# Alternating heads in the sample products, row tiles for small products, and two layers written out

## The chip, the cores and the metric

The kernel runs on one core of one Trainium2 chip. The metric is the device time of one execution in microseconds (us); lower is better. A core has a matrix engine (TensorE, PE in the profile, with its weight loads listed as PEld), a vector engine (VectorE, DVE), a scalar engine (ScalarE, ACT), a general engine (GpSimd, POOL) and a queue engine (SyncE, SP). They run their own instruction streams and meet at semaphores. Data lies in SBUF (128 partitions); TensorE writes to PSUM, in banks of 512 fp32 columns.

## The reference

One step of a two-layer recurrent decoder, on 512 prompt tokens of one sequence and 8 sample sequences of 4 tokens each, so 544 token columns in all. The core of a layer:

```python
h = _rmsnorm(x, P['norm_mix'])
u = h @ P['w_in']                       # one projection, columns split among three branches and the gates
o_a = rwkv7(...)                        # 8 heads x 64, state [value, key], low-rank decay, rate and gate
ob  = retention(...)                    # 4 heads x 128
oc  = hgrn2(...)                        # 4 heads x 128
p = jnp.einsum('btcw,cwd->btcd', o, P['w_branch'])
m = jnp.sum(sigmoid(gates) * p, axis=2)
x = x + m @ P['w_out']
h2 = _rmsnorm(x, P['norm_ffn'])
gt, up = jnp.split(h2 @ P['w_ffn_in'], 2, axis=-1)
x = x + (jax.nn.silu(gt) * up) @ P['w_ffn_out']
```

Everything is fp32. A final RMSNorm gives y, and each branch also returns its new states, for the prompt and for each sample. The model width is 1024, the feed-forward width 2816.

## The kernel before, in words

**Layout.** Channels lie on partitions, tokens on columns. X holds the residual as 8 tiles of 128 x 544. Each large product is made of three fp32r products (high weights with high rows, high with low, low with high), in two column halves of 272 (`three_products`, L672). Weights come by DMA on SP's queue into a ring of four buffers; POOL splits each half tile into a high and a low part (`split_columns`, L511: one copy at L519, one subtraction at L521); TensorE takes it from there.

**Layers and stages.** Every engine has its own program. Each loops over the two layers in a hardware loop on a register `l` (L416, L545, L741, L1198, L1593). A layer has these sections: the rank projections ("lora"), a first group of projections, four stages (one per group of 128 channels of each branch), the merge of the branches, the output projection, and the two feed-forward products. On TensorE the four stages are written out in Python; on the other engines the first three are a loop and the last one is written out. Semaphore values that depend on `l` are worked out in registers before the wait.

**Within a stage** TensorE's instructions stand in an order written by hand. Small products of the branches alternate with pieces of large projections, put there with `fill(a, b)` (L777; one step is 6 passes of 272 columns). Small products take turns in two PSUM tensors Q0 and Q1, each with two banks; `wait_free` waits until the one before was taken out, `filled` gives it to the engine that takes it out.

The parts that the change touches, in the order of a stage:

- *Rank products* (L768 to L770): `square` makes "zw" and "za" with 128-row weights of which only 64 rows are nonzero, then "zg". They use Q0, Q1, Q0, so "zg" waits until ScalarE has taken "zw" out (L1225). An fp32 product is two passes on the array, so each of these is four passes.
- *Sample products* of the RWKV branch: "XT" (L924 to L928) and the last part of "A_out" (L948 to L952). For each of the two heads (partitions 0 to 63 and 64 to 127) and each of the 8 samples there is one product of a 64 x 64 state with 4 columns, that is 32 passes. Head 0's eight come first, then head 1's. Both heads write one PSUM bank, on different partitions. All other products of this branch go through `heads` (L734), which does head 0 and head 1 in turn.
- *Sample key-values* (L973 to L979) for the branches B and C: two products of 32 rows (the 32 sample tokens) with 512 columns each, into the two banks of one PSUM tensor. The left operand is a transposed key (KTK), taken out by ScalarE (`key_tokens`, L1345); the right one is the values repeated per sample and masked (VMB), made by POOL (`sample_values`, L558) from values that ScalarE took out (`values`, L1242).
- In branch C the order is `key_values` (L964), `sample_key_values`, then `output` (L981), which waits until VectorE has chained four states (`states`, L1805).

**The end of a layer.** The second half of the last product fills four PSUM tensors. VectorE adds them to X (`add_to_x`, L1937), ScalarE squares each tile (L1152), VectorE sums the squares (`add_square`, L1525). TensorE takes the mean (`norm`, L719), ScalarE makes the inverse root, and VectorE scales. For the next layer's rank projections ScalarE and VectorE also make a high and a low part of X without the norm (`plain_rows` L1176, `plain_low` L1533), SP loads the two weight tiles, and POOL splits them (`rank_halves`, L535). Being inside the loop, this happens after the last layer too, where nothing uses it. After the loop VectorE makes the 8 tiles of y (L2008), and SP stores them with one DMA of 2176 KB once all are there (L491).

Of the kernel before, what the change touches and what calls it, by code (L numbers as in the profile page):

```python
# [28 lines left out]
ACT = mybir.ActivationFunctionType  # L29
# [146 lines left out]
def trunk(nc, A, OUT, XD):  # L176
    with ExitStack() as ctx:
# [33 lines left out]
        LPAR = sb("LPAR", DEPTH + 1, 2 * KD + 2)  # L211
# [83 lines left out]
        ATT, KTK, SS, VMB, OSB, OSQ = ({n: carve(w) for n in "BC"} for w in (TOK, 5 * P, 4 * P, DEC_B * P, TOK, TOK))  # L295
# [95 lines left out]
        def _(sp):  # L391
            sp.dma_start(PAR[:], A["par"]).then_inc(par_loaded, 16)
            for dst, n in ((X, "x"), (K["mean128"], "mean128"), (K["eps"], "eps"), (LPAR[:, 0:DEPTH], "lpar"), (SHINL, "shinl")):
                sp.dma_start(dst[:], A[n]).then_inc(first_loaded, 16)
# [21 lines left out]
            with sp.Fori(0, DEPTH) as l:  # L416
# [68 lines left out]
                for t in range(2):  # L485
                    load(l + 1, "lora", 0, f"t{t}", A["w_lora"][bass.ds(l * (2 - 2 * DEPTH) + (2 * DEPTH - 2 + t), 1)])
# [4 lines left out]
            sp.wait_ge(h_ready, (DEPTH + 1) * KD)  # L491
            sp.dma_start(OUT["y"], H[:]).then_inc(out_sems["y"], 16)
# [4 lines left out]
            sp.wait_ge(out_sems["y"], 16)  # L497
# [5 lines left out]
        def _(pool):  # L503
# [41 lines left out]
            with pool.Fori(0, DEPTH) as l:  # L545
# [8 lines left out]
                def stage(j, last):  # L554
# [101 lines left out]
                rank_halves(l + 1)  # L656
# [3 lines left out]
        def _(pe):  # L660
# [80 lines left out]
            with pe.Fori(0, DEPTH) as l:  # L741
# [19 lines left out]
                def stage(j, last):  # L761
                    ph, turn = ("last", 0) if last else ("stage", j)
                    it = pe.snap(l * STAGES + j)
# [4 lines left out]
                    square(l, ph, turn, "zw", LWJ[:, 0], TW)  # L768
                    square(l, ph, turn, "za", LWJ[:, 1], TW)
# [178 lines left out]
                    for h in range(2):  # L948
                        q = slice(HD * h, HD * h + HD)
                        for s in range(DEC_B):  # L950
# [185 lines left out]
        def _(act):  # L1136
# [61 lines left out]
            with act.Fori(0, DEPTH) as l:  # L1198
# [282 lines left out]
                for k in range(4, KD):  # L1481
                    plain_rows(k)
# [683 lines left out]
```

## Time and profile before

| | |
|---|---|
| median of three timed runs | 2654.09 us (2652.81 to 2654.24) |
| the profiled execution, its own time | 2649.46 us |
| its span (first to last instruction) | 2647.8 us |
| TensorE matmul busy | 2541.5 us, 96% |
| VectorE, ScalarE, GpSimd busy | 1341.4, 704.2, 1387.8 us |
| mean granted TensorE clock | 0.990 |

A duration of one pass on TensorE includes its way through the array, and passes overlap; what a pass costs is the distance between starts. Times in the rows are counted from the span's start.

### The profile page before, as it was taken

The numbers are of one execution on the slowest core, as the hardware profiler recorded it, in microseconds if no ns is written. First come the engines' busy times: TensorE is split into PE (matmuls) and PEld (weight loads), VectorE is DVE, ScalarE is ACT, GpSimd is POOL, SyncE is SP. The second block draws the span as 40 slices with busy tenths as digits, with TensorE's granted clock in tenths as the row PEclk, the third lists the DMA queues.
The fourth block names the chain that finished last, engine by engine and source line by source line (L and its number), as shares of the span: only waits on it lengthen the run. The fifth ranks groups of instructions, "written<-read, shape, count | busy, mean of one in ns | idle before, by whom it ended". The sixth has DMA issues, their size and how long they took to land.

```text
span 2647.8 us, 63674 instructions
## 1 busy us (share of the span) xinstructions
PE 2541.5 (96%) x24404; PEld 2420.5 (91%) x24404; DVE 1341.4 (51%) x1928; ACT 704.2 (27%) x1250; POOL 1387.8 (52%) x1187
## 2 busy tenths in 40 slices
PE   6999999999999999999999999999999999999996
PEld 6889899899899999999888998998988999999996
DVE  7535446356356633346664463463563565333465
ACT  4323223223232211112342232232231422111122
POOL 6446355255356655556662552553544566555564
PEclk9999999999999999999999999999999999999998
DMA  5222122122136322212421221221312453222122
GB/s 189 64 67 90 45 85 91 38 95 70 46 123 208 104 88 87 87 58 85 130 76 45 91 81 38 95 72 42 107 54 80 131 181 100 87 89 87 58 83 95
DMA packets 84534, 234.37 MB, mean 89 GB/s; under 512 B 12176, under 2 KB 16032, under 8 KB 83312
## 3 DMA queue, kind: packets, MB, share of 16 engines
q1 hardware_dynamic: 61488, 179.29, 22.3%
q10 hardware_dynamic: 19296, 39.66, 4.2%
q0 software_dynamic: 3552, 12.56, 1.4%
q8 instruction: 152, 2.49, 0.4%
q14 instruction: 46, 0.38, 0.0%
HBM read 199.48 MB, written 31.98 MB: 87 GB/s over the span
## 4 chain that ended last, share of the span: by engine, by line
PE 79%; DVE 8%; PEld 4%; ACT 3%; issue 3%; POOL 1%; DMA 1%; DVEq 0%; SPq 0%; ACTq 0%; PEldq 0%; POOLq 0%
PE psP L676 44%; PE psQ L676 15%; PE psQ L738 8%; PEld psP L676 3%; PE psQ L1004 2%; PE psQ L731 2%; PEld psQ L676 1%; PE psQ L977 1%; PE psP L994 1%; PE psP L738 1%; DVE BIG L1762 1%; PE psP L988 1%; PE psQ L969 1%; ACT BIG L1220 1%; DVE BIG L1638 1%
## 5 line engine op out<-in xcount | busy, mean ns | idle before, releaser
L519 POOL TENSOR_SCALAR WS<-W 128x512 fp32r<-128x512 f32 (+1 forms) x396 | 301.8, 762 | 685.5 <-PEq L670 389.5
L676 PE MATMUL psP<-HH,WS 128*128 128x272 f32 x2400 | 525.7, 304 | 12.9 <-DVE HL L1556 6.8
L676 PE MATMUL psP<-BIGR 128*128 128x272 f32 x3360 | 468.3, 290 | 6.6 <-PE psQ L676 3.6
L676 PEld LDWEIGHTS psP<-BIGR 128*128 128x128 f32 x3360 | 437.3, 189 | 11.6 <-issue 8.6
L676 PE MATMUL psP<-HH,WR 128*128 128x272 f32 x2144 | 446.8, 290 | 0.0
L676 PE MATMUL psP<-HL,WS 128*128 128x272 f32 x2144 | 446.6, 290 | 0.0
L521 POOL TENSOR_TENSOR WR<-W,WS 128x512 fp32r<-128x512 f32 x284 | 401.1, 1412 | 23.7
L676 PEld LDWEIGHTS psP<-HH,WS 128*128 128x128 f32 x2400 | 375.8, 190 | 32.1 <-issue 14.3
L676 PE MATMUL psQ<-BIGR,WS 128*128 128x272 f32 x2848 | 388.7, 288 | 1.5 <-DVE BIGR L1556 1.4
L676 PEld LDWEIGHTS psQ<-BIGR,WS 128*128 128x128 f32 x2848 | 367.9, 188 | 3.1 <-DVE BIGR L1556 2.9
L676 PEld LDWEIGHTS psP<-HL,WS 128*128 128x128 f32 x2144 | 340.9, 191 | 0.0
L676 PEld LDWEIGHTS psP<-HH,WR 128*128 128x128 f32 x2144 | 339.2, 191 | 0.0
L738 PE MATMUL psQ<-BIG 64*64 64x64 f32 (+1 forms) x4864 | 237.6, 234 | 34.6 <-DVE BIG L1762 18.1
L738 PEld LDWEIGHTS psQ<-BIG 64*64 64x64 f32 x4864 | 185.6, 134 | 80.1 <-issue 65.2
L521 POOL TENSOR_TENSOR BIGR<-W,BIGR 128x512 fp32r<-128x512 f32 (+1 forms) x128 | 233.9, 1828 | 10.7
L519 POOL TENSOR_SCALAR BIGR<-W 128x512 fp32r<-128x512 f32 (+1 forms) x128 | 104.1, 813 | 232.9 <-PEq L670 148.3
L521 POOL TENSOR_TENSOR WS<-W,WS 128x512 fp32r<-128x512 f32 (+1 forms) x112 | 214.7, 1917 | 9.3
L1556 DVE TENSOR_TENSOR UBR<-BIG,BIGR 128x544 fp32r<-128x544 f32 x88 | 128.2, 1459 | 115.3 <-ACT BIGR L1191 114.9
L676 PE MATMUL psP<-BIGR,WS 128*128 128x272 f32 x608 | 117.6, 297 | 22.7 <-POOL WR L521 17.6
L1191 ACT ACTIVATE BIGR<-BIG 128x544 fp32r (+1 forms) x112 | 71.4, 656 | 210.6 <-PE psQ L676 207.1
L1220 ACT ACTIVATE BIG<-psQ 128x192 f32<-128x192 f32 (+4 forms) x184 | 50.7, 276 | 248.4 <-PE psQ L738 239.0
L676 PEld LDWEIGHTS psP<-BIGR,WS 128*128 128x128 f32 x608 | 94.2, 196 | 23.1 <-POOL WR L521 17.6
(297 smaller groups left out, 3344.9 us busy)
## 6 DMA issues: line engine op xcount, KB each, us to landing
W<-in_w_stage SPq DMA_DIRECT2D x88, 512.0 KB, 3.6
W<-in_w_f SPq DMA_DIRECT2D x88, 512.0 KB, 3.6
W<-in_w_gate SPq DMA_DIRECT2D x48, 512.0 KB, 4.0
W<-in_w_f SPq DMA_DIRECT2D x88, 256.0 KB, 2.6
gates_waiting<-GB ACTq DMA_DIRECT2D x48, 272.0 KB, 4.0
W<-in_w_br SPq DMA_DIRECT2D x48, 256.0 KB, 2.7
BIG<-gates_waiting ACTq DMA_DIRECT2D x36, 272.0 KB, 3.9
W<-in_w_out SPq DMA_DIRECT2D x16, 512.0 KB, 3.6
```

The costliest lines, as they stand in the source:

```text
L519: pool.tensor_scalar(high, src, 1.0, 0.0, ALU.mult, ALU.add).then_inc(high_part[q], 1)
L521: pool.tensor_tensor(low, src, high, ALU.subtract).then_inc(split[q], 1)
L676: mm = pe.matmul(out[:, a, 0:HT], a_, x_[:, a * HT:(a + 1) * HT], start=(first and n == 0), stop=(last and n == 2))
L731: mm = pe.matmul(b[:, a, 0:HT], weights, src[:, a * HT:(a + 1) * HT], start=True, stop=True)
L738: mm = pe.matmul(out[q], a[q], b[q], start=start, stop=stop, skip_group_check=True)
L969: mm = pe.matmul(b[:, 0, c * P:(c + 1) * P], KTK[n][:, c * P:(c + 1) * P], vt[:, c * P:(c + 1) * P], start=True, stop=True)
L977: mm = pe.matmul(b[:, a], KTK[n][0:DEC, SEQ:SEQ + P], VMB[n][0:DEC, a * 512:(a + 1) * 512], start=True, stop=True)
L988: pe.matmul(o, vt[:, c * P:(c + 1) * P], ATT[n][:, c * P:(c + 1) * P], start=True, stop=(c == 0))
L1004: mm = pe.matmul(b[:, 0, c * P:(c + 1) * P], KS[:, c * P:(c + 1) * P], q[:, c * P:(c + 1) * P], start=True, stop=True)
L1191: act.activation(v, src, ACT.Copy).then_inc(rows_high, 1)
L1220: act.activation(dst, src, kw.pop("func", ACT.Copy), **kw).then_inc(emptyof(ph, use), 1)
L1556: tt(v, src, high, ALU.subtract).then_inc(rows_split, 1)
```

## The change

1. All five engines' loops over the layers become Python loops, so both layers are written out, and `l` is a number and no register.
2. In "XT" and "A_out" the loop over samples is outside and the loop over heads inside.
3. "zw" and "za" become one function: four products of 64 rows, on partitions 0 to 63 and 64 to 127 in turn, after waiting for both banks.
4. The two sample key-value products stand on partitions 0 to 31 and 32 to 63. ScalarE takes out two more copies of 32 x 128 per branch and stage (values, keys), and VMB is 64 partitions x 512 in place of 32 x 1024.
5. After the last layer nothing is prepared for a next one. In the last half of both layers the adds and the sums of squares alternate. y is stored by four DMAs of two tiles, behind the stores of the shift states, each as soon as its tiles are there.

```diff
-            with sp.Fori(0, DEPTH) as l:
+            for l in range(DEPTH):
...
-                for t in range(2):
-                    load(l + 1, "lora", 0, f"t{t}", A["w_lora"][bass.ds(l * (2 - 2 * DEPTH) + (2 * DEPTH - 2 + t), 1)])
+                for t in range(2) if l < DEPTH - 1 else ():
+                    load(l + 1, "lora", 0, f"t{t}", A["w_lora"][2 * l + 2 + t:2 * l + 3 + t])
...
-            sp.wait_ge(h_ready, (DEPTH + 1) * KD)
-            sp.dma_start(OUT["y"], H[:]).then_inc(out_sems["y"], 16)
             sp.wait_ge(S["shout"], DEPTH * STAGES)
             sp.dma_start(OUT["sh"], SHOUT[:]).then_inc(out_sems["sh"], 16)
             sp.wait_ge(lr_up, DEPTH)
             sp.dma_start(OUT["shl"], SHOUTL[:]).then_inc(out_sems["shl"], 16)
-            sp.wait_ge(out_sems["y"], 16)
+            for k in range(0, KD, 2):
+                sp.wait_ge(h_ready, DEPTH * KD + k + 2)
+                sp.dma_start(OUT["y"][:, k:k + 2], H[:, k:k + 2]).then_inc(out_sems["y"], 16)
+            sp.wait_ge(out_sems["y"], 16 * KD // 2)
...
-                        pool.tensor_tensor(blocks(VMB[n][0:DEC], P), bc(v[0:DEC, SEQ:SEQ + P], 1, DEC_B),
-                                           bc(K["maskd"][0:DEC], 2, P), ALU.mult).then_inc(S[f"{n}_vm"], 1)
+                        pool.tensor_tensor(blocks(VMB[n][0:2 * DEC], P), bc(v[0:2 * DEC, SEQ:SEQ + P], 1, DEC_B // 2),
+                                           bc(K["maskd"][0:2 * DEC], 2, P), ALU.mult).then_inc(S[f"{n}_vm"], 1)
...
-                rank_halves(l + 1)
+                if l < DEPTH - 1:
+                    rank_halves(l + 1)
...
+                    def pair_ranks():
+                        banks = [wait_free(pe, l, ph, turn, use) for use in ("zw", "za")]
+                        for a in range(2):
+                            for n, b in enumerate(banks):
+                                q = slice(HD * n, HD * n + HD)
+                                mm = pe.matmul(b[:, a, 0:HT], LWJ[q, n], TW[q, a * HT:(a + 1) * HT], start=True, stop=True)
+                                if a:
+                                    mm.then_inc(fullof(ph, ("zw", "za")[n]), 1)
...
-                    square(l, ph, turn, "zw", LWJ[:, 0], TW)
-                    square(l, ph, turn, "za", LWJ[:, 1], TW)
+                    pair_ranks()
                     square(l, ph, turn, "zg", LWJ[:, 2], TG)
...
-                    for h in range(2):
-                        q = slice(HD * h, HD * h + HD)
-                        for s in range(DEC_B):
+                    for s in range(DEC_B):
+                        for h in range(2):
+                            q = slice(HD * h, HD * h + HD)
                             mm = pe.matmul(b[q, 0, 4 * s:4 * s + 4], SD[q, HD * s:HD * s + HD], WQ[0][q, 8, 4 * s:4 * s + 4],
                                            start=True, stop=True, skip_group_check=True)
...
                         for a in range(2):
-                            mm = pe.matmul(b[:, a], KTK[n][0:DEC, SEQ:SEQ + P], VMB[n][0:DEC, a * 512:(a + 1) * 512],
+                            q = slice(DEC * a, DEC * a + DEC)
+                            mm = pe.matmul(b[:, a], KTK[n][q, SEQ:SEQ + P], VMB[n][q],
                                            start=True, stop=True)
...
                         act.activation(U_[:, 3 * TOK:3 * TOK + SEQ], b[:, 0], ACT.Copy)
+                        act.activation(U_[DEC:2 * DEC, 3 * TOK + SEQ:3 * TOK + SEQ + P], b[0:DEC, 1, 0:P], ACT.Copy)
                         taken(f"{n}_vt", U_[0:DEC, 3 * TOK + SEQ:3 * TOK + SEQ + P], b[0:DEC, 1, 0:P])
...
+                        act.activation(KTK[n][DEC:2 * DEC, SEQ:SEQ + P], b[0:DEC, 1, 0:P], ACT.Copy, **scale)
                         taken(f"{n}_kt", KTK[n][0:DEC, SEQ:SEQ + P], b[0:DEC, 1, 0:P], **scale)
...
-                layer_params(l + 1)
+                if l < DEPTH - 1:
+                    layer_params(l + 1)
                 for k in range(4):
                     low_rows(1, k + 1)
-                    plain_low(l + 1, k)
+                    if l < DEPTH - 1:
+                        plain_low(l + 1, k)
                     add_square(2 * l + 2, k, k % 2)
...
-                add_outputs(1)
+                add_output(1, 0)
                 for k in range(4, KD):
+                    if k < KD - 1:
+                        add_output(1, k - 3)
                     add_square(2 * l + 2, k, k % 2)
-                for k in range(4, KD):
+                for k in range(4, KD) if l < DEPTH - 1 else ():
                     plain_low(l + 1, k)
```

## Rows read from the trace of the kernel before

**Rows 1.** The page, busy time and share of the span by engine.

```profile
PE 2541.5 (96%) x24404; PEld 2420.5 (91%) x24404; DVE 1341.4 (51%) x1928; ACT 704.2 (27%) x1250; POOL 1387.8 (52%) x1187
```

**Rows 2.** Waits of weight loads: total us, times, longest us.

```profile
PEld psQ L738 <- issue: 65.2, 219, 1.2
```

**Rows 3.** Timeline of PE, sample products: start, us from first start to last end.

```profile
157.75 0.41 PE L676 MATMUL psP<-HH,WR 128*128 128x272 f32 x2
158.09 1.82 PE L927 MATMUL psQ<-BIG,SD 64*64 64x4 f32 x32
...
163.38 1.94 PE L738 MATMUL psQ<-BIG 64*64 64x512 f32 x8
165.15 0.40 PE L738 MATMUL psP<-BIG 64*64 64x64 f32 x8
165.38 1.77 PE L951 MATMUL psP<-BIG,SD 64*64 64x4 f32 x32
```

**Rows 4.** Timeline of PE, sample key-values of branch B.

```profile
184.88 1.98 PE L977 MATMUL psQ<-BIG 32*128 32x512 f32 x4
186.79 0.38 PE L1004 MATMUL psQ<-BIG 128*128 128x128 f32 x1
```

**Rows 5.** Timeline of PE, key-values and output of branch C.

```profile
224.47 1.05 PE L969 MATMUL psQ<-UC,BIG 128*128 128x128 f32 x8
...
227.36 0.71 PE L988 MATMUL psP<-BIG,UC 128*128 128x128 f32 x4
```

**Rows 6.** Timeline of DVE in the same stretch.

```profile
225.88 1.12 DVE L1812 SCALAR_TENSOR_TENSOR BIG<-BIG,psQ 128x128 f32<-128x128 f32 x3
```

**Rows 7.** Timeline of ACT in the same stretch.

```profile
223.29 0.25 ACT L1220 ACTIVATE BIG<-psQ 32x128 f32<-32x128 f32 x1
```

**Rows 8.** Timeline of PE, rank products of the first stage.

```profile
62.73 2.00 PE L731 MATMUL psQ<-TW,LWJ 128*128 128x272 f32 x8
64.61 1.18 PE L731 MATMUL psQ<-TG,LWJ 128*128 128x272 f32 x4
```

**Rows 9.** Timeline of ACT there.

```profile
63.84 0.72 ACT L1148 ACTIVATE BIG<-psQ,PJ 128x544 f32<-128x544 f32 x1 [2.18 <-PE psQ L731]
```

**Rows 10.** The layer loop's line on PE's sequencer: duration ns min/median/max.

```profile
L741 PEldq COMPARE_BRANCH  x2: 67/2091/4115, 1315.5 to 2622.9; - x2
```

**Rows 11.** One line of semaphore waits on PE's sequencer: duration ns min/median/max.

```profile
L374 PEldq ALU_OP  x666: 32/32/36, 35.1 to 2236.2; - x167
```

**Rows 12.** Timeline of PE between the layers.

```profile
1320.02 1.27 PE L676 MATMUL psP<-BIGR,WS 128*128 128x272 f32 x4 [5.04 <-issue]
...
1328.89 1.08 PE L724 MATMUL psQ<-UC,c_mean 128*128 128x272 f32 x4
```

**Rows 13.** Timeline of DVE between the layers.

```profile
1316.39 5.66 DVE L1531 TENSOR_TENSOR UC<-UC 128x544 f32<-128x544 f32 x4 [0.31 <-DVE X L1940]
```

**Rows 14.** Timeline of DVE behind the last product.

```profile
2620.20 0.72 DVE L1940 TENSOR_TENSOR X<-X,psP 128x544 f32<-128x544 f32 x1 [1.14 <-PE psP L676]
...
2623.85 5.62 DVE L1531 TENSOR_TENSOR UC<-UC 128x544 f32<-128x544 f32 x4 [0.31 <-DVE X L1940]
```

**Rows 15.** All sums of squares: duration ns min/median/max.

```profile
L1531 DVE TENSOR_TENSOR UC<-UC x40: 708/837/1778, 12.0 to 2627.8; 128x544 f32<-128x544 f32 x40
```

**Rows 16.** DMA issues: count, size, median us from issue to landing.

```profile
out_ret_s<-BIG ACTq DMA_DIRECT2D x8, 512.0 KB, 2.6
...
out_y<-H SPq DMA_DIRECT2D x1, 2176.0 KB, 6.6
```

**Rows 17.** Stretches: length, busy us by engine, granted clock (PEclk), DMA share, GB/s.

```profile
592.40:595.80 3.40, 3.40 (x16) 3.38 (x15) 0.00 (x0) 2.14 (x4) 0.00 (x0) 0.50 0.00 0
1320.00:1326.20 6.20, 6.18 (x27) 6.19 (x28) 4.80 (x6) 3.81 (x5) 1.65 (x2) 0.50 0.07 25
1899.70:1903.00 3.30, 3.30 (x16) 3.30 (x16) 0.00 (x0) 2.63 (x4) 0.00 (x0) 0.50 0.00 0
2622.50:2629.50 7.00, 0.00 (x0) 0.00 (x0) 6.44 (x7) 3.53 (x7) 5.57 (x5) 0.80 0.00 1
```

More of the change, by code:

```diff
@@ L294, in trunk @@
         at[0] = AR_AT
-        ATT, KTK, SS, VMB, OSB, OSQ = ({n: carve(w) for n in "BC"} for w in (TOK, 5 * P, 4 * P, DEC_B * P, TOK, TOK))
+        ATT, KTK, SS, VMB, OSB, OSQ = ({n: carve(w) for n in "BC"} for w in (TOK, 5 * P, 4 * P, 4 * P, TOK, TOK))
         SS = {n: v.rearrange("p (a b) -> p a b", b=P) for n, v in SS.items()}
@@ L392, in _ @@
             sp.dma_start(PAR[:], A["par"]).then_inc(par_loaded, 16)
-            for dst, n in ((X, "x"), (K["mean128"], "mean128"), (K["eps"], "eps"), (LPAR[:, 0:DEPTH], "lpar"), (SHINL, "shinl")):
+            for dst, n in ((X, "x"), (K["mean128"], "mean128"), (K["eps"], "eps"), (LPAR, "lpar"), (SHINL, "shinl")):
                 sp.dma_start(dst[:], A[n]).then_inc(first_loaded, 16)
@@ L544, in _ @@
             pool.sem_inc(pool_go, 1)
-            with pool.Fori(0, DEPTH) as l:
+            for l in range(DEPTH):
                 for half in range(2):
@@ L739, in heads @@
                 return mm
-            with pe.Fori(0, DEPTH) as l:
+            for l in range(DEPTH):
                 for half in range(2):
@@ L947, in stage @@
                     heads(o, TK[:, 3, 8], AK[:, 8, HD:2 * HD], False, False)
-                    for h in range(2):
-                        q = slice(HD * h, HD * h + HD)
-                        for s in range(DEC_B):
+                    for s in range(DEC_B):
+                        for h in range(2):
+                            q = slice(HD * h, HD * h + HD)
                             mm = pe.matmul(ob[q, 1, 4 * s:4 * s + 4], SD[q, HD * s:HD * s + HD], AR[q, 8, 1, 4 * s:4 * s + 4],
@@ L1196, in high_h @@
                     high(HH[:, k], NT[k % 2])
-            with act.Fori(0, DEPTH) as l:
+            for l in range(DEPTH):
                 norm(l, "norm1")
@@ L1591, in shift @@
                 return dve.tensor_copy(last[:, :, 1:1 + DEC_B], up[:, 0:n, 1 + SEQ + 4:UPW:5])
-            with dve.Fori(0, DEPTH) as l:
+            for l in range(DEPTH):
                 norm(l, LP[:, 0:KD], ROWS["H1"], HL1, l * 16 + 16)
@@ L1979, in _, with add_output @@
                 gated(FF_T // 2 - 1, True)
-                def add_outputs(half):
-                    for o in range(4):
-                        add_to_x("ffn2", half, f"o{o}", 4 * half + o)
+                def add_output(half, o):
+                    add_to_x("ffn2", half, f"o{o}", 4 * half + o)
                 dve.sem_inc(dve_go, 1)
@@ L1989, in _ @@
                 low_rows(1, 0, (0,))
-                add_outputs(0)
+                for o in range(4):
+                    add_output(0, o)
                 low_rows(1, 0, (1,))
                 clear_sum()
-                layer_params(l + 1)
+                if l < DEPTH - 1:
+                    layer_params(l + 1)
                 for k in range(4):
                     low_rows(1, k + 1)
-                    plain_low(l + 1, k)
+                    if l < DEPTH - 1:
+                        plain_low(l + 1, k)
                     add_square(2 * l + 2, k, k % 2)
@@ L2000, in _ @@
                     low_rows(1, i)
-                add_outputs(1)
+                add_output(1, 0)
                 for k in range(4, KD):
+                    if k < KD - 1:
+                        add_output(1, k - 3)
                     add_square(2 * l + 2, k, k % 2)
-                for k in range(4, KD):
+                for k in range(4, KD) if l < DEPTH - 1 else ():
                     plain_low(l + 1, k)
```

11 lines of the change are left out of this document (5 added, 6 removed).

## The prediction, written before the result was known

> **What bounds the kernel now.** I read the page first: matmuls keep TensorE busy for 96% of the span, every other engine for about half or less [rows 1]. So a microsecond that TensorE no longer needs is a microsecond of time, unless its next instruction then waits for another engine. The list of waits is the second view: the longest sum in the stages is 219 short gaps of its sequencer that no other engine ends [rows 2], so there TensorE mostly sets the pace. The third view is the timeline around each edited line, to see who comes next. The fourth is the two ends of a layer, where TensorE is idle.
>
> **Sample products (8 stages, two places).** XT is 32 passes in 1.82 us, A_out 32 passes in 1.77 us [rows 3], so about 0.055 us a pass although a pass streams 4 columns. Right before A_out `heads` alternates the two heads: 8 passes of 64 columns, and the next work starts 0.23 us later [rows 3], 0.029 us a pass. With the same order I take 0.029 for the sample passes: 32 x (0.055 - 0.029) = 0.83 us at most; the first pass and the way out of the array stay, so I take 0.69 each. That is 16 x 0.69 = 11.0 us. Bounds: 0 (no overlap) and 16 x 0.83 = 13.3. What follows is triggered by TensorE (fills, then ScalarE's copy), so it moves along.
>
> `heads` writes both halves into one PSUM bank, as the sample products do, and its passes overlap all the same [rows 3]. [...] I go by the rows.
>
> **Sample key-values, branch B.** Four passes take 1.91 us until the next product starts [rows 4]. On two row tiles two passes can run beside each other. The trace has no pair of tiles that share all 128 array columns; the nearest row is 8 passes of 512 columns that alternate row halves with column halves, 1.77 us until the next product, 0.22 us a pass [rows 3], against 0.48 here. So I take half of the streaming, 4 x 0.22 = 0.88, less a little for the start: 0.86 us x 8 = 6.9. Bounds: 0 and 8 x 1.0.
>
> **Sample key-values, branch C.** The output product starts at 227.36, and the state chain of VectorE that it waits for ends at 225.88 + 1.12 = 227.00 [rows 5, 6]. That chain starts from the key-values before, not from the sample key-values. TensorE would finish these 0.9 us earlier and wait 0.9 us longer: 0.
>
> **What this needs from others.** ScalarE makes four more copies of 0.25 us a stage [rows 7]. The tightest place is branch C's keys: the copy ends at 223.54, the key-values start at 224.47 [rows 5, 7], behind three fill steps, so 0.9 us covers 0.25: 0. Were that cover gone, it would be 0.25 x 8 = 2.0. POOL's mask product gets half as many columns per partition; POOL is off the path here.
>
> **Rank products.** Eight passes start at 62.73, and zg starts at 64.61 [rows 8]. In between ScalarE takes zw out from 63.84 to 64.56, having waited for TensorE [rows 9], and zg starts 0.05 us behind that. If the two row tiles overlap, zw and za both end where zw alone ends now, ScalarE starts at the same time, and zg too: TensorE saves 0.9 us and waits 0.9 us longer. Gain 0. The change of tile size costs about 0.1 (two full passes start at 157.75 and cost 0.24 together, the 64-row ones start at 158.09 [rows 3]): I book -0.1 x 8 = -0.8. If they don't overlap, zw is full after six passes in place of four, 2 x 0.235 later: -(0.47 + 0.1) x 8 = -4.6. Both ends stay in the range.
>
> **Both layers written out.** TensorE's jump back to the loop's head took 4.12 us [rows 10]; it is idle for 5.04 us, and then the clock is at 0.50 (1.2 GHz) for about 6.2 us [rows 12, 17], half of which, 3.1 us, is lost. Up to the mean of squares at 1328.89 stand 48 passes: 8.87 us, or 5.8 at the full clock. TensorE stopped at 1314.98; with 0.4 for what is left to issue they would run from 1315.4 to 1321.2. The mean of squares then needs VectorE's sums, which end at 1316.39 + 5.66 = 1322.05 now [rows 13] and about 0.5 earlier with the adds and sums alternating, since VectorE is the engine that is busy there. So this product moves from 1328.89 to about 1321.8: 7.1 us; bounds 6.5 and 7.7. The store of the second half of X waits for the last add, now some 2.5 us later; its reader stands behind this mean and four tiles of the norm, so 0. Waits on a register cost an instruction of 0.032 us (666 at one line [rows 11]). They count only where the sequencer isn't ahead: at most one in each of the 219 gaps [rows 2], 7.0 us; I take a third, 2.4. Other engines' registers are hidden behind TensorE: 0.
>
> **The end.** The four adds start at 2620.20, 0.72 us each; the four sums take 5.62 us and end at 2629.47 [rows 14], with POOL busy for 5.57 of 7.0 us there [rows 17], splitting weights that nobody uses. The shortest sum takes 0.708 [rows 15]. I take POOL as what stretches the others: 8 operations of 0.72 and 7 gaps of 0.15 end at 2627.0, 2.5 us earlier. The product, inverse root and scaling behind stay as they are. The store of y is 2176 KB and 6.6 us [rows 16]; with four stores only the last 544 KB come after the last tile. A 512 KB store takes 2.6 us [rows 16]; the one before it may still be under way, so I take 3.3 saved of the 4.0. Sum 5.8; bounds 3.3 (sums not faster) and 7.9 (full saving, and a mean of squares that still finds the fast clock, 1.2). The stores of the shift states go ahead of y on SP's queue and wait for nothing new.
>
> **Clock.** In the first layer's third stage the granted clock fell to 0.50 for 3.4 us [rows 17], right behind the 16 passes of 4 columns of a branch's sample output; that costs half of it, 1.7 us. Six of the 16 sample outputs of branches B and C are followed by such a fall; the last begins just before 1899.7 [rows 17]. TensorE now waits 0.9 us longer just ahead of branch C's output, so I expect one or so more: -2. Bounds: +10 (none left) and -17 (ten more, one behind each output).
>
> **Sum.** 11.0 + 6.9 + 0 - 0.8 + 7.1 + 2.4 + 5.8 - 2 = 30.4, so 30 us. The profiled execution took 2649.46 us, 1.7 more than its span; this gives 2619 there. It lies 4.6 us below the median of the timed runs, so for these I forecast 2654.1 - 30 = 2624 us.
>
> **Rivals.**
> - *Row tiles don't overlap.* Key-values gain 0, ranks lose 4.6: 30.4 - 6.9 - 3.8 = 20, so 2634. For it: no row has this shape. Against it: the 512-column row above.
> - *One bank, no overlap.* The sample products gain 0: 30.4 - 11 = 19, so 2635. Against it: `heads` in the rows. [...]
> - *The saved time is waited out.* The chains of VectorE and ScalarE in a stage are the real pace, and only the ends gain: 7.1 + 5.8 = 13, so 2641. For it: zg and branch C's output are such places. Against it: TensorE is busy for 96% of the span [rows 1], so few places are like these.
> - *The clock falls more often.* Ten more falls in place of one: 30.4 - 15 = 15, so 2639. For it: more idle time ahead of the sample outputs. Against it: the other passes become denser.
> - *Each change of row tile empties the array.* Then a sample pass takes its whole way through, 0.20 us (eight passes in 0.40, less seven starts of 0.029 [rows 3]), where it now costs 0.055. 512 passes x 0.145 = +74, and the 11 are lost: 2654 - 19 + 74 = 2709. It would be slower from about 0.094 us a pass, where 512 x 0.039 eats the other 19. Against it: `heads` changes tile every two passes.
>
> **How the numbers follow.** Forecast 0.62 (its own range 2613 to 2635), tiles without overlap 0.12, one bank 0.06, waited out 0.12, clock 0.05, emptied array 0.03. The range goes from 2609 (the clock's and the registers' good bounds, +12 and +5, together) to 2642, which takes in the centre of the third rival; a tenth is left out on either side. A difference of 0.2%, 5.3 us, is about what a measurement can tell. Faster by more than that are the first five cases but for a sixth of the third rival and a little of the others: 0.93; within it 0.03; slower 0.04.
>
> **What would show it.** Right: XT and A_out at about 1.1 us; branch B's next level 1.0 us behind the sample key-values, branch C's output still 0.36 us behind the state chain; zg unchanged behind zw; no gap of 5 us between the layers and a clock of 1.00 there; sums of squares of 0.7 us at the end. Wrong: a sample product that stays at 1.8 us, a new wait of TensorE in the stages that is as long as what was saved, or more than ten stretches at 0.50.

## The result, and the profile after

The changed kernel took 2639.67 us (median of 7 runs, 2632.52 to 2641.93), the kernel before, on the same chip, 2652.81 us (7 runs): ratio 0.9948, 95% interval 0.9933 to 0.9964, or 14 us (10 to 18) faster. The forecast was 30 us faster. The time lies in the forecast's range, but less than half of the forecast gain came. The profiled execution took 2636.9 us with a span of 2635.2; that of before 2649.46 and 2647.8.

The page after, against [rows 1]: busy time and share of the span by engine. The shares have hardly moved.

```profile
PE 2524.9 (96%) x24404; PEld 2409.9 (91%) x24404; DVE 1327.1 (50%) x1918; ACT 711.6 (27%) x1274; POOL 1364.3 (52%) x1179
```

I cut both spans at the same places, at the weight loads of the first rank product of a stage, of branch C's output and of the mean of squares at the end. Times in us; "low" is the number of 3.4 us stretches at the granted clock 0.50 in which TensorE works. In before a pass of 272 columns costs 0.227 us at 0.50 (592.72 to 595.44), which is 1.2 columns a ns, and 0.125 us at 1.00 (61.73 to 62.48).

| section | before | after | difference | low before | low after |
|---|---|---|---|---|---|
| start to the first rank product | 62.6 | 64.3 | +1.7 | 1 | 0 |
| stages 1 to 3 | 542.0 | 539.3 | -2.6 | 1 | 4 |
| stage 4 up to branch C's output | 164.8 | 168.2 | +3.4 | 0 | 2 |
| from there over the layer's end to stage 5 | 596.3 | 593.6 | -2.7 | 3 | 3 |
| stages 5 to 7 | 546.8 | 542.0 | -4.8 | 4 | 5 |
| stage 8 up to branch C's output | 164.8 | 165.5 | +0.8 | 0 | 1 |
| from there to the last mean of squares | 552.4 | 549.2 | -3.2 | 1 | 1 |
| last mean of squares to the end | 18.2 | 13.0 | -5.2 | - | - |
| sum | 2647.8 | 2635.2 | -12.6 | 10 | 16 |

The sample products and the sample key-values, in the timeline of PE (start, us from first start to last end), against [rows 3, 4]:

```profile
160.05 1.10 PE L939 MATMUL psQ<-BIG,SD 64*64 64x4 f32 x32
161.08 0.52 PE L678 MATMUL psP<-HH,WS 128*128 128x272 f32 x2
...
166.62 1.05 PE L963 MATMUL psP<-BIG,SD 64*64 64x4 f32 x32
167.60 0.52 PE L678 MATMUL psP<-HH,WS 128*128 128x272 f32 x2
...
185.45 1.13 PE L990 MATMUL psQ<-BIG 32*128 32x512 f32 x4
186.51 0.71 PE L1017 MATMUL psQ<-BIG 128*128 128x128 f32 x4
```

XT costs 1.03 us until the next product (before 1.75), A_out 0.98 (1.70), the key-values 1.06 (1.91): 0.72, 0.72 and 0.85 less.

Branch C's output and the rank products in the same view, against [rows 5, 8]. The time in brackets is idle time ahead of the instruction, and what ended it:

```profile
228.40 0.68 PE L1001 MATMUL psP<-BIG,UC 128*128 128x128 f32 x4 [0.57 <-DVE BIG L1828]
```
```profile
64.34 1.19 PE L772 MATMUL psQ<-TW,LWJ 64*128 64x272 f32 x8
66.33 1.18 PE L733 MATMUL psQ<-TG,LWJ 128*128 128x272 f32 x4 [0.80 <-ACT BIG L1161]
...
607.03 1.18 PE L733 MATMUL psQ<-TG,LWJ 128*128 128x272 f32 x4 [2.16 <-ACT BIG L1161]
```

The pair takes 1.19 us where zw and za took 2.00, and zg then waits for ScalarE, so it starts 1.99 us behind the pair (1.88 before). In the last stage of each layer it waits 2.16 us. ScalarE's timeline there shows why:

```profile
604.96 1.28 ACT L1161 ACT_TABLE_LOAD   x1 [6.03 <-PE psQ L772]
606.26 1.32 ACT L1161 ACTIVATE BIG<-psQ,PJ 128x544 f32<-128x544 f32 x2
```

In the kernel before, in the same view:

```profile
602.53 1.28 ACT L1148 ACT_TABLE_LOAD   x1 [2.60 <-DVE RCJ L1632]
```

There the sigmoid's table load, 1.28 us, started 2.15 us ahead of the rank products (604.68); now it waits for TensorE's product itself. In ScalarE's instructions the wait on the product's semaphore now stands at 604.90, right ahead of the load, and so in the second layer (1908.71); before, and in the stages that are still a loop, it stands on the activation behind the load (605.80 in before; in the changed kernel's stage 3 the load starts at 421.01, the activation at 424.19). What changed for this stage is that its semaphore values no longer depend on a register.

Between the layers, in the timeline of PE, against [rows 12]:

```profile
1319.73 0.74 PE L678 MATMUL psP<-BIGR,WS 128*128 128x272 f32 x4 [0.53 <-PE psQ L678]
...
1326.57 1.16 PE L726 MATMUL psQ<-UC,c_mean 128*128 128x272 f32 x4 [0.56 <-DVE UC L1547]
1328.19 0.77 PE L678 MATMUL psP<-BIGR,WS 128*128 128x272 f32 x4 [0.47 <-DVE BIGR L1552]
...
1330.96 0.77 PE L678 MATMUL psP<-BIGR,WS 128*128 128x272 f32 x4 [0.70 <-DVE BIGR L1552]
...
1338.19 0.49 PE L678 MATMUL psP<-HH,WS 128*128 128x272 f32 x2 [2.43 <-issue]
```

The gap of 5.04 us is gone. From the restart to the mean of squares it is 6.84 us (8.87 before), but from the mean to the next layer's first product on HH 11.62 (9.35 before, at 1338.24): TensorE now waits for VectorE's low rows. VectorE's timeline has them before and after:

```profile
1321.97 2.86 DVE L1536 SCALAR_TENSOR_TENSOR BIGR<-X,LP,BIGR 128x544 fp32r<-128x544 f32 x4
```
```profile
1326.34 5.26 DVE L1552 SCALAR_TENSOR_TENSOR BIGR<-X,LP,BIGR 128x544 fp32r<-128x544 f32 x4
```

Before, they were done 4 us ahead of the mean of squares; now they start just ahead of it and take 5.26 us instead of 2.86. TensorE's last product of the layer ends at 1314.97 before and at 1319.20 after. Counted from there the mean of squares comes 7.4 us later instead of 13.9, which is 6.5 sooner, but the first product on HH 19.0 instead of 23.3, which is only 4.3 sooner.

Behind the last product, in the timeline of DVE and the DMA issues, against [rows 14, 16]:

```profile
2615.47 0.72 DVE L1956 TENSOR_TENSOR X<-X,psP 128x544 f32<-128x544 f32 x1 [1.12 <-PE psP L678]
...
2620.55 1.54 DVE L1547 TENSOR_TENSOR UC<-UC 128x544 f32<-128x544 f32 x2 [0.26 <-DVE X L1956]
```
```profile
out_y<-H SPq DMA_DIRECT2D x4, 544.0 KB, 2.7
```

From the first add to the last sum it is 6.6 us (9.3 before).

The granted clock, in stretches around branch B's and C's sample output of stage 1 (length, busy us of PE, PEld, DVE, ACT, POOL, then the clock, DMA share, GB/s), against [rows 17]:

```profile
192.88:196.10 3.22, 3.22 (x29) 3.22 (x29) 1.46 (x3) 0.69 (x2) 2.64 (x4) 1.00 0.26 108
196.10:199.51 3.41, 3.41 (x17) 3.41 (x17) 1.90 (x4) 0.00 (x0) 1.64 (x2) 0.50 0.14 56
...
230.24:233.65 3.41, 3.41 (x29) 3.37 (x30) 0.00 (x0) 1.18 (x3) 0.00 (x0) 1.00 0.37 154
233.65:237.06 3.41, 3.41 (x14) 3.06 (x13) 0.00 (x0) 1.46 (x2) 0.00 (x0) 0.50 0.00 0
```

TensorE was busy all through the stretches ahead of the falls; what it did there first is the 16 passes of 4 columns (192.88 to 194.6 and 230.46 to 232.2). 11 of the 16 sample outputs of B and C are followed by such a stretch, where 6 were. From XT to branch C's output a stage takes 66.8 us in stages 2 and 7, with none inside, and 68.3 in the other six, with one: 1.5 us each.

A last thing that before did not have, in the timeline of PE in stage 4 and in the DMA queues of the microsecond from 688 (packets, MB, share):

```profile
688.85 0.43 PE L740 MATMUL psP<-BIG 64*64 64x64 f32 x8
690.71 0.33 PE L740 MATMUL psP<-BIG 64*64 64x64 f32 x4 [1.43 <-issue]
```
```profile
q8 instruction: 1, 0.02, 5.5%
```

TensorE stops for 1.43 us where no engine holds it, shortly behind a transfer of the instruction queue. Stage 7 has the same (1.40 us). Right behind each of the two stops the granted clock falls for one stretch, here at 691.0 and in stage 7 at 1814.0:

```profile
691.00:694.40 3.40, 3.40 (x39) 3.14 (x39) 0.28 (x1) 0.23 (x1) 1.77 (x2) 0.50 0.33 98
```

The list of waits has for the short gaps of TensorE's weight loads, against [rows 2]:

```profile
PEld psQ L740 <- issue: 65.9, 214, 1.5
```

### The profile page after: what moved, and what is told of

It reads as the page before. It is cut to its first block, busy times and chain, and to the rows that moved or that the text cites. A ratio compares the mean times of both kernels' runs of the same rounds, so it can differ in the third digit from the quotient of the medians.

```text
span 2635.2 us, 61597 instructions
## 1 busy us (share of the span) xinstructions
PE 2524.9 (96%) x24404; PEld 2409.9 (91%) x24404; DVE 1327.1 (50%) x1918; ACT 711.6 (27%) x1274; POOL 1364.3 (52%) x1179
## 4 chain that ended last, share of the span: by engine, by line
PE 82%; DVE 5%; PEld 4%; ACT 4%; issue 3%; POOL 0%; DMA 0%; DVEq 0%; ACTq 0%; PEldq 0%; POOLq 0%; SPq 0%
PE psP L678 47%; PE psQ L678 15%; PE psQ L740 9%; PEld psP L678 3%; PE psQ L1017 2%; PE psQ L733 2%; PEld psQ L678 1%; PE psP L1007 1%; PE psP L740 1%; PE psP L1001 1%; PE psQ L981 1%; DVE BIG L1685 1%; DVE UC L1547 1%; DVE HL L1572 0%; ACT BIG L1233 0%
## 5 line engine op out<-in xcount | busy, mean ns | idle before, releaser
L678 PE MATMUL psP<-HH,WS 128*128 128x272 f32 x2400 | 527.6, 305 | 11.5 <-issue 5.2
L740 PE MATMUL psQ<-BIG 64*64 64x64 f32 (+1 forms) x4864 | 239.0, 235 | 36.1 <-issue 18.4
L740 PEld LDWEIGHTS psQ<-BIG 64*64 64x64 f32 x4864 | 186.4, 134 | 81.7 <-issue 65.9
L678 PEld LDWEIGHTS psP<-BIGR,WS 128*128 128x128 f32 x608 | 91.4, 191 | 22.6 <-issue 18.4
```

Of the source, the lines that this page charges most:

```text
L678: mm = pe.matmul(out[:, a, 0:HT], a_, x_[:, a * HT:(a + 1) * HT], start=(first and n == 0), stop=(last and n == 2))
L740: mm = pe.matmul(out[q], a[q], b[q], start=start, stop=stop, skip_group_check=True)
```

## The experiments

My theory after these readings: the products gain what was booked, the clock takes part of it back, and the written-out layers lose what they gain. The rivals: the saved time is waited out in the stages, or the end is what failed. Each kernel ran 4 to 12 times, in turns with the kernel before; ratios are to that. "Clock" is the median over the runs of the mean granted clock, "low" as above with those behind a sample output in brackets.

| kernel | median us | ratio, 95% interval | clock | low |
|---|---|---|---|---|
| before | 2648.9 to 2652.8 | 1 | 0.988 | 10 (6) |
| changed | 2639.67 | 0.9948, 0.9933 to 0.9964 | 0.987 | 16 (11) |
| e1_heads_apart | 2648.25 | 0.9989, 0.9980 to 0.9998 | 0.988 | 17 (10) |
| e2_one_tile_kv | 2643.14 | 0.9976, 0.9965 to 0.9986 | 0.988 | 14 (8) |
| e3_full_ranks | 2638.02 | 0.9958, 0.9944 to 0.9971 | 0.988 | 13 (9) |
| e4_row_tiles_only | 2640.14 | 0.9961, 0.9948 to 0.9974 | 0.984 | 19 (14) |
| e5_dense | 2632.90 | 0.9932, 0.9919 to 0.9945 | 0.994 | 4 (0) |
| e6_table_early | 2633.43 | 0.9934, 0.9920 to 0.9948 | 0.986 | 19 (15) |
| e7_waits_covered | 2625.89 | 0.9900, 0.9883 to 0.9917 | 0.989 | 17 (11) |
| e9_before_dense | 2655.35 | 1.0014, 1.0006 to 1.0023 | 0.992 | 7 (0) |
| b1_combined | 2618.65 | 0.9886, 0.9871 to 0.9900 | 0.992 | 8 (4) |
| b4_no_spread | 2619.62 | 0.9895, 0.9881 to 0.9909 | 0.989 | 12 (7) |
| b2_combined_loops | 2624.72 | 0.9910, 0.9897 to 0.9923 | 0.989 | 11 (5) |
| b3_layers_and_end | 2652.21 | 1.0013, 1.0005 to 1.0022 | 0.990 | 10 (7) |
| c1_end_only | 2644.87 | 0.9981, 0.9972 to 0.9990 | 0.989 | 13 (7) |
| c2_layers_mended | 2646.88 | 0.9991, 0.9980 to 1.0002 | 0.990 | 9 (5) |
| c3_best | 2622.92 | 0.9901, 0.9888 to 0.9915 | 0.990 | 10 (6) |

Differences below are differences of ratios times 2650 us; two ratios leave about 3 to 6 us open.

**One product edit taken back at a time.** e1 puts the loop over heads outside again:

```
-                    for s in range(DEC_B):
-                        for h in range(2):
+                    for h in range(2):
+                        for s in range(DEC_B):
```

> The changed kernel, but XT and the sample part of A_out go through one head after the other again. Theory (each part gains what its rows say, and the clock takes part of it back): XT and A_out back at 1.8 us, so 16 x 0.72 = 11.5 us more than the changed kernel's 2639.7, about 2651, and 1.7 us less or more for each stretch at the 0.50 clock that goes or comes (the changed kernel's profile has 16 of 3.4 us ahead of the end). Rival (the time saved here is waited out by chains of other engines): 2640 to 2643 with the same number of stretches.

10.9 us slower than the changed kernel, at about the same number of stretches. The sample products are worth what their rows say.

e2 has the sample key-values on one row tile, without the second copies:

```
-                            mm = pe.matmul(b[:, a], KTK[n][q, SEQ:SEQ + P], VMB[n][q],
+                            mm = pe.matmul(b[:, a], KTK[n][0:DEC, SEQ:SEQ + P], VMB[n][0:DEC, a * 512:(a + 1) * 512],
```

> The changed kernel with the sample key-values in four passes on one row tile, as before (no second copies of keys and values). Theory: branch B loses 8 x 0.85 = 6.8 us, branch C nothing since its wait of 0.57 us for the state chain goes; about 2646.5, and 1.7 us less or more for each stretch at 0.50 that goes or comes. Rival (waited out): 2640 with the same number of stretches.

7.4 us slower, as the theory says, give or take 5.

e3 has full rank products:

```
-                    pair_ranks()
+                    square(l, ph, turn, "zw", LWJ[:, 0], TW)
+                    square(l, ph, turn, "za", LWJ[:, 1], TW)
```

> The changed kernel with the rank products zw and za as two full products again. Theory: the pair on row tiles is 0.9 us shorter and zg then waits 0.8 us longer for ScalarE, so this kernel takes as long as the changed one less 0.1 a stage: 2639, and 1.7 us less or more for each stretch at 0.50 that goes or comes. Rival (the row tiles save time here too): 8 x 0.8 = 6.4 us more, 2646.

2.7 us slower, with some 5 us open on either side. The runs don't decide between 0 and 6.4; the wait of 0.80 us at zg speaks for the theory.

**The products alone.** e4 is the kernel before with the edits that e1 to e3 take back, and none of the others.

> The kernel before with the three edits of the products alone (sample products alternate, row tiles for key-values and ranks); layers as a loop and the end as before. Theory (clock): 11.5 + 6.8 - 0.8 = 17.5 us of TensorE's time go, and the sample outputs of the stages are followed by 3 to 9 more stretches at 0.50 than the 6 of before, 5 to 15 us: 2640 to 2650. Rival 1 (the written-out layers are what costs; the clock is as before): 2635. Rival 2 (waited out): 2650 with the stretches of before.

10 us faster than before (7 to 14) at the lowest clock of all: 14 of its 16 sample outputs are followed by a stretch at 0.50. The theory's range held; both rivals are out. Its stretches around branch B's output in stage 1:

```profile
190.50:193.70 3.20, 3.20 (x28) 3.04 (x28) 2.55 (x4) 0.04 (x1) 2.19 (x4) 1.00 0.00 0
193.70:197.10 3.40, 3.40 (x17) 3.40 (x17) 1.50 (x4) 0.64 (x2) 1.63 (x3) 0.50 0.41 159
```

**The clock.** e5 spreads the passes and leaves the work as it is:

```
                                            start=False, stop=(s == DEC_B - 1), skip_group_check=True)
+                            if s in between:
+                                fill(between[s], between[s] + 1)
...
-                    output("B", UB[:, 3 * TOK:], QD)
+                    output("B", UB[:, 3 * TOK:], QD, {1: 53, 3: 54, 5: 55})
                     level(3)
-                    fill(53, 57)
+                    fill(56, 57)
...
-                    output("C", UC[:, 3 * TOK:], QP)
-                    fill(83, 86)
+                    output("C", UC[:, 3 * TOK:], QP, {2: 83, 5: 84})
+                    fill(85, 86)
```

> The changed kernel with projection steps put between the 4-column passes of the sample outputs: three of the four that follow in branch B, two of the three in branch C; nothing is added or left out. Theory (the clock falls because of these passes in a row): the stretches at 0.50 behind sample outputs go, 10 of them in the changed kernel's profile at 1.5 to 1.6 us each, so about 2639.7 - 15 = 2625 in the median. Rival (the saved time is waited out, the clock is only a sign of waiting): the stretches stay or the time does not follow them, 2638 to 2642.

All stretches behind sample outputs are gone, in the same place as above:

```profile
192.90:196.30 3.40, 3.40 (x30) 3.24 (x28) 2.01 (x4) 0.00 (x0) 2.21 (x4) 1.00 0.12 51
196.30:199.70 3.40, 3.23 (x27) 3.01 (x26) 0.75 (x3) 1.20 (x3) 0.97 (x1) 1.00 0.26 106
```

But only 4.2 us are gained, with some 5 open, not 15. In the profile the clock gives about 11 x 1.5 = 16 us and the spread itself costs 1.4 us a stage, 11 us: from XT to branch C's output 67.35 us instead of 66.8 without a stretch, and from there to the next rank products 16.18 instead of 15.3. Most of that is new waits. The longest, in e5's list of waits (total us, times, longest us):

```profile
PE psQ L733 <- ACT BIG L1376: 4.8, 8, 0.6
```

That is branch C's variance: its output ends two steps later. A level of branch C waits 0.24 us for VectorE in the same way. So it is shown that these passes in a row bring the falls, and my price for the cure was wrong.

e9 does the same to the kernel before.

> The kernel before with its sample outputs' 4-column passes spread between projection steps as in the changed kernel's trial, and nothing else changed. Theory: the six stretches at 0.50 behind its sample outputs go, 6 x 1.5 = 9 us less than before: ratio 0.9966. Rival (falls are not due to these passes): same as before, 1.000.

3.7 us slower. Here too no sample output is followed by a stretch, but four stretches now begin 3 us behind the start of XT (stages 1, 4, 5, 7), whose 32 passes of 4 columns still take 1.8 us there. The cost of the spread is not paid back by six stretches less four.

The runs of one kernel say the same without any edit. Three runs of e2 at 0.986 took 2648.7 to 2649.2 us, three at 0.989 and 0.990 took 2637.2 to 2642.3. Over 143 runs of these 17 kernels 0.001 of mean clock goes with 2.1 us within a kernel (correlation -0.88). 0.001 of 2640 us is 5.3 us at 0.50, or 1.55 stretches, so 1.4 us each.

**The waits.** e6 has one more instruction on ScalarE:

```
+                act.activation(EARLY[:, 0:1], K["eps"][:, 0:1], ACT.Sigmoid)
                 gate = stage(STAGES - 1, True)
```

> The changed kernel with one 1-element sigmoid of ScalarE ahead of the last stage of each layer, so that its table is loaded before TensorE's rank products are there. Theory: zg's wait in the last stages falls from 2.16 to 0.80 us, 2 x 1.36 = 2.7 us less, 2637, and 1.6 us less or more for each stretch at 0.50 that goes or comes. Rival (the wait has another cause): zg waits 2.16 us still.

3.7 us faster, with zg's wait in the last stages nearly back to that of the others (0.88 instead of 0.80):

```profile
602.73 1.28 ACT L1433 ACT_TABLE_LOAD   x1 [0.89 <-ACT GB L1234]
...
607.88 1.32 ACT L1162 ACTIVATE BIG<-psQ,PJ 128x544 f32<-128x544 f32 x2 [3.65 <-PE psQ L773]
608.65 1.18 PE L734 MATMUL psQ<-TG,LWJ 128*128 128x272 f32 x4 [0.88 <-ACT BIG L1162]
```

The cause of that wait is shown by the profile; the 3.7 us alone are within what the runs leave open.

e7 puts work into the waits, taken from where it stood behind them:

```
                     pair_ranks()
+                    project_step(l, ph, turn, "B1", 0)
                     square(l, ph, turn, "zg", LWJ[:, 2], TG)
...
                     sample_key_values("C")
+                    fill(83, 84)
```

> The changed kernel with work put where TensorE now waits: the first projection step of B1 between the rank pair and zg, and the first of the three fills behind branch C's output ahead of it. Theory: zg's 0.80 us and branch C's 0.57 us are filled, 8 x (0.7 + 0.5) = 9.6 us less, 2630, and 1.6 us less or more for each stretch at 0.50 that goes or comes. Rival (another engine's chain sets the pace there): the waits only move to the next product that needs ScalarE or VectorE, 2637 to 2640.

12.7 us faster than the changed kernel. Branch C's wait is gone in all eight stages and zg's in six; in stages 4 and 8, where the table load stands, 0.85 and 0.90 us are left. What the rank pair and branch C save is there, but only for a kernel that puts work behind it. The rival that the chains set the pace falls.

**The layers and the end.** b3 is the kernel before with the written-out layers and the new end (the change without its product edits), c1 with the new end alone:

```
-                add_outputs(1)
+                add_output(1, 0)
                 for k in range(4, KD):
+                    if k < KD - 1:
+                        add_output(1, k - 3)
                     add_square(2 * l + 2, k, k % 2)
... and y in four stores, as in the change
```

> The kernel before with the layers written out and the new end alone; all products as before. The forecast's terms for this part were 7.1 + 2.4 + 5.8 = 15.3 us: 2637 against 2652. Theory from the profile of the changed kernel: between the layers 4.3 and the end 7.9 are gained; 1.7 at the start, 2.7 for the table behind the rank products and 2.8 to 4.3 for two gaps of TensorE are lost: 3.5 to 5 us, 2647, ratio 0.998, and 1.6 us less or more for each stretch at 0.50.

> The kernel before with the new end alone, layers still a loop: the last four adds alternate with the sums (in both layers) and y leaves in four stores. Theory: the four stores give 4.5 us (the stretch from the last mean of squares to the end was 18.2 us in loops with one store, 13.7 with four), the sums stay slow because POOL still splits the weights of a layer that does not come; 2651 - 4.5 = 2646.5, ratio 0.998, give or take 1.6 us for a stretch at 0.50. Rival (the forecast's price, 5.8 with faster sums): 2645.

The end is worth 5.0 us; both together 3.4 us less than nothing. So written-out layers cost 8.5 us here (5 to 12), where 9.5 were booked. Stage by stage against c1, TensorE's weight loads fall behind in few places: 1.36 us at zg in stages 4 and 8 (the table), single gaps of 0.68 us in stage 1 and 1.65 us in stage 6, and 1.0 us at the start although c1 has one stretch more there. From branch C's output in stage 4 to stage 5 it is 594.8 us with three stretches in c1 and 592.0 with one in b3, so what is gained there, 2.8 us, is no more than the two stretches that the loop has around its jump. The places named lose 6 us, so these two profiles locate 3 of the 8.5 us; b3's profiled run, 2647.63 us, was one of its faster ones. The rest is not located.

c2 mends b3: the table early, and the next layer's rows 4 to 7 made as soon as their squares are there, with the mean of squares behind the first tile that reads them:

```
                     square(2 * l + 2, k, k % 2)
+                    if l < DEPTH - 1:
+                        plain_rows(k)
... VectorE's plain_low of rows 4 to 7 likewise, behind the sums 5, 6 and 7
-                    if half:
+                    if half and l == 0:
                         norm(l, "norm1", 2 * l)
                     for t in range(2):
+                        if half and t and l:
+                            norm(l, "norm1", 2 * l)
```

> Layers written out and the new end, all products as before, with two mendings: the table of the last stages loaded early, and between the layers the second four rows of the next layer's input made as soon as their squares are there, the mean of squares behind the first of the two tiles that read them. Theory (the written-out layers lost their gain to late rows and the table): 2.7 for the table and about 2 for the rows less than without them (2652.2 there), 2647.5, ratio 0.9995. Rival (the gain is lost at the start and in the gaps of TensorE alone): 2651 to 2652.

5.8 us faster than b3, and still 2.6 behind c1, which these runs don't tell from nothing.

**Together.** b1 is e6 and e7 with one step inside each sample output; b4 is the same without that step; b2 is b1 with looped layers and c1's end; c3 is b1 with c2's early rows.

> The changed kernel with what the trials point to: the table loaded early, a projection step ahead of zg and one ahead of branch C's output, and one projection step in the middle of each sample output's 4-column passes. Theory: the covered waits gave 2625.9; the table gives 2.7 more; one step inside costs 0.13 us twice a stage, 2.1; if it keeps the clock up, some ten stretches of 1.55 us go: 2625.9 - 2.7 + 2.1 - 15 = 2610. If one step is not enough (rival), the stretches stay: 2625.

> The same without the step inside the sample outputs: 2625.9 - 2.7 = 2623, with 11 to 17 stretches at 0.50. Its distance to the kernel with the step is what the clock gives less 2.1 us.

> The same as the combined kernel, but with the two layers as a loop (so no early table is needed), with the adds that alternate and y in four stores. Theory (writing the layers out gains 4 to 5 us between the layers, and loses about 5: 1.2 at the start, 1.8 in the last stages beside the table, some 3 in stage 7): the same as the combined kernel within 3 us, 2608 to 2613. Rival (the jump's 5 us and the low clock behind it are a real gain of written-out layers): 2616 to 2618.

> The combined kernel (2618.7) with the rows of the next layer made early as above: 2 us less, 2616.5, give or take 1.6 us for a stretch at 0.50. Rival (the rows are not what ends last): 2618.5.

b1 is the fastest at 2618.65 us, 30 us below before. The step inside gives no difference that these runs can tell (8 stretches instead of 12). b2 is 6 us slower than b1 (1 to 11), at a clock lower by 0.003, which would be worth as much. But part of that clock is the loop's own, since one of its stretches begins at the jump (1311.1), and in the profiles 2.8 us of b1's lead lie in the last section ahead of the last mean of squares (549.2 us against 552.0), 1.2 of them in the last adds and sums: 6.62 us with POOL idle, 7.79 with POOL splitting weights for 6.57 of them. So what the written-out layers are worth with their table early is not shown. c3 is not faster than b1 (4 us slower, with 5 open), so the theory that the late rows are what costs has no support here; with early rows the mean of squares comes 12.7 us behind the restart (6.8 in b1) and the first product on HH 20.6 (18.4).

## Why the prediction was wrong, point by point

- **Sample products (11.0) and branch B (6.9): right.** The rows give 16 x 0.72 = 11.5 and 8 x 0.85 = 6.8, the runs 10.9 and 7.4. The rivals "row tiles don't overlap", "one bank" and "each change empties the array" are out. No run shows row tiles that a common bank holds up, as the rival at 2635 has it: XT writes one bank from both row halves, 32 passes in 1.03 us or 0.03 us a pass, and with the heads apart they cost 1.75 in before.
- **Branch C (0) and ranks (-0.8): right.** Waits of 0.57 and 0.80 us took the place of what was saved. e7 shows the better edit: the saving counts where other work stands behind it.
- **Both layers written out (7.1) and register waits (2.4): this is the step that failed.** It was booked at +9.5 us; b3 against c1 has it at -8.5 (5 to 12 lost). The working went from TensorE's jump to the mean of squares and stopped there. Counted from the last product that mean did come 6.5 us sooner, but the forecast took this whole gain as gained. The next product on HH also needs the rank projections, and these wait for VectorE's low rows, which are made behind the last sum of squares; it came 4.3 us sooner (the section of the table gained 2.7, since a stretch more, at 865.1, lies in it ahead of the last product). Nor did I ask what constant waits do to the other engines: the table load took over the wait, 2 x 1.36 us in the profile. TensorE's short gaps came to 65.9 us, 214 times, against [rows 2]; without the one of 1.5 us in stage 7 that is 0.8 us less, where 2.4 were booked. And TensorE got gaps of its own, 1.4 us twice, each with a stretch at 0.50 right behind it, 1.5 us more. In the changed kernel's profile that is 4.3 gained, and 2.7, 2.8, 3.0 and the 1.7 of the start lost: -5.9. c2, which mends the table and the rows, gets 5.8 us of b3's loss back.

  The gaps in detail: each of the 12 profiles with written-out layers has at least one gap of over 1.2 us between weight loads that begins 83 to 86 us into a stage, 15 in all, and a transfer of the instruction queue begins 2.2 to 2.8 us ahead of the restart each time; the five profiles with looped layers have none. Behind 12 of the 15 a stretch at 0.50 begins within 2 us of the restart. That the transfer is what stops TensorE is not shown by a run of its own. The loop's jump in before, 4.12 us on the sequencer, looks alike: a transfer of that queue begins at 1317.27, 2.7 us ahead of the restart at 1320.02.
- **The end (5.8): the mechanism right, the size too small.** In the changed kernel's profile it is 5.2 us behind the mean, and the sums end 2.7 sooner behind the first add: 7.9, which was the upper bound. The working put the faster sums down to POOL alone. In c1 POOL still splits weights, 6.6 us of the time from the first add to the last sum, and that time is 7.8 us already, where before it was 9.3, so 1.5 of the 2.7 come with the alternation and 1.2 with a POOL that is idle there (0.00 us busy in the changed kernel). c1 as timed gives 5.0.
- **Clock (-2): too small.** Six stretches more at 1.5 us are 9 us in the profiled execution; the bound of -17 held. Five of the six lie behind sample outputs. Of the forecast's signs of being wrong this one came: 16 stretches, where it named more than ten. The end hides this in the mean clock, since some 21 us at 0.50 in before (from 2626.7) and 12 after (from 2623.0) lie where TensorE has nearly nothing left to do.

In the profiled execution: products 18.3, end 5.2 + 3.2, between the layers 2.7, together 29.4. Against it stand the clock, the table 2.7, the gaps 2.8, the ranks 0.8 and the start 1.7. The start is counted by its length, and one of the ten stretches of before lies in it, so the stages have seven more, 10.5 us. Together that is 18.5, which leaves 10.9 against 12.6 measured; 1.7 us are not accounted for. The start's 1.7 us I cannot trace to one instruction: VectorE's last four low rows, with POOL at work beside them in both kernels, take 5.64 us instead of 4.61 and end at 30.3 us instead of 28.3, and no written-out kernel reaches its first rank product before 63.9 us, no looped one after 63.2.

That the time lies in the range is in part luck: the layers fell short by some 15 to 18 us and the clock by 7 to 9, while the range had been drawn wide for other reasons. Two rivals name almost the measured time, 2641 (the saved time is waited out) and 2639 (ten more falls), but neither is what the runs show: the products' gain is there in e1, e2 and e4, and the profile has six stretches more, not ten, beside losses that this rival does not know. The lower end of the range, 2609, is 2 us above what its two bounds give (2624 - 12 - 4.6); nothing hangs on it.

What stays open: why more sample outputs are followed by a stretch with the new products. The same instructions have one in stage 1 and none in stage 2. And whether, and why, the instruction transfers hold TensorE at these places only. The sum of the parts as timed (18.3 + 5.0 - 8.5 less a clock of 6 to 9) is 6 to 9 us, the whole 14; each part leaves 3 to 6 us open.

## What to carry to other kernels

When an edit shortens one product, put the next independent piece of work into the wait that it will leave, in the same edit: that was worth as much here (12.7 us in e7) as the whole change (14). Follow the gain past the first product that comes sooner, to the first one that needs another engine. Before writing out a loop, look at what every engine will then do ahead of its waits, table loads above all (1.28 us each here; zg's wait went from 0.80 to 2.16 us). And runs of 4-column passes can cost the clock behind them (11 of 16 sample outputs of the changed kernel, none of e5's): count the stretches at 0.50 in every variant before comparing times of less than 1%, and weigh the cure, since the spread that removed all of them in e5 cost 11 of the 16 us that it saved.

## What the runs showed of the hardware that was not expected

- The granted clock fell to 0.50 for 3.4 us although TensorE was busy for all of the 3.4 us ahead: so behind 11 of 16 sample outputs in the changed kernel and 14 of 16 in e4, each of 16 passes of 4 columns, and in e9 behind four XT of 32 such passes; 1.5 us lost each in the changed kernel. With other passes in between, none of 16 outputs was followed by one (e5, e9).
- A wait on the same semaphore stood ahead of a table load in one place and behind it in another: in both written-out last stages of the changed kernel ahead (604.90 and 1908.71), and the 1.28 us of load started only when the wait had ended (604.96 and 1908.78); in the stages in a loop behind, so that in stage 3 the load started at 421.01, 3.18 us ahead of the activation.
- Row tiles that share all 128 columns overlapped: with 64 rows, eight passes took 1.19 us where eight passes of 128 rows took 2.00; with 32 rows, four passes took 1.06 on two tiles instead of 1.91 on one.
- In straight code TensorE stopped for 1.3 to 2.3 us, each time with a transfer of the instruction queue that began 2.2 to 2.8 us ahead of the restart: 15 times in 12 profiles.
